# Where the second expert step's routing and its first values stand in a one-core decoder step

## The chip, the cores and the metric

The kernel runs on one core of one Trainium2 chip. The metric is the device time of one execution in microseconds. Three runs of the kernel before gave 2838.07, 2838.53 and 2838.80 us, a median of 2838.53 us. The profile shown below is of one further execution.

## The reference, cut to what matters

The reference computes one layer of a convolutional decoder for 256 prompt tokens and 32 sample tokens. Its last part is a mixture of 16384 small experts. Each token gets a query, `q = u @ w_q`, and for each of 8 heads two halves of the query are scored against 128 keys each; the best 16 pairs name 16 experts:

```
q = (ub @ w_q).reshape(PEER_BLOCK, N_PEER_HEADS, 2, D_SUBKEY)
s = jnp.einsum('thpk,hpnk->thpn', q, sub_keys)
v, i = lax.top_k(s, TOPK)
...
eid = (i1 * N_KEYS + i2).reshape(PEER_BLOCK, N_PEER_HEADS * TOPK)
act = jax.nn.gelu(jnp.einsum('td,tkd->tk', ub, peer_u[eid]), approximate=False)
return jnp.einsum('tk,tkd->td', g * act, peer_v[eid])
```

So for every token and head, 16 rows of `peer_u` (2048 numbers, 8 KB) are dotted with the token, and 16 rows of `peer_v` are summed with the weights that come out. After that come a residual and a layer norm.

## The kernel before, in words

The kernel first computes the layer's matrix products, with weights streamed from memory, and then the experts.

**The products.** Each weight matrix is read in groups of 512 columns; a group is eight units of 128 x 2 x 512 numbers (512 KB). A unit goes through four hands. SP loads it into one of four `raw` buffers (L382), once DVE has finished the unit four before. ACT rounds it into `wH` (L906, function `weights` of the scalar block), once it has landed and PE has finished the unit four before. DVE writes the rest into `wL` (L1325, function `weights` of the vector block) and counts `lo_ready`. PE then runs 24 matmuls for it (L610, L612, L614). The last product is the query product with `w_q`: four groups i of eight units u, 32 units, named here (i, u). After group 0 the first two heads' scores are known early (`scFirst`); after group 3 PE scores all heads in three rounds (L792, L797) and ACT copies each round into `scores` (L1152), counting `scores_out` up to 4.

**The experts.** The work is 18 steps; a step is one head of one tile of 128 tokens (or a share of the samples). Of a step with routing `idxU` known, POOL gathers 16 rows per token from `peer_u`, one indirect DMA of 1 MB for each k, into `uRing` (u rows, `gather_u`, L475), and DVE dots each with the tokens (L1770). ACT applies gelu and the softmax's exponential (L1190, L1191), DVE makes the weights (`weigh`, L1756 to L1759), ACT makes a diagonal matrix of each weight (L1198), and PE adds up the value rows (L859), which POOL gathered from `peer_v` into the four buffers of `vRing` (`gather_v`, L482). A value buffer is free for row k+4 when PE has finished row k (`v_done`); a u buffer when DVE has finished its dot (`dot_done`). POOL's list for step s is written out: u row k of step s, then value k of step s-1, for k from 0 to 15; it is one queue, so whatever waits in it holds what is behind it. `vRing` lies where the queries lie, so no value may be asked for before the last scores are copied (`scores_out` at 4).

**The first step's dots inside the query product.** Step 0 is special. Its routing is made during the query product: `early_candidates(0)` behind unit (1, 4) and `first_choice` (which calls `choose(0)`) behind (1, 5). Its 16 u rows go through three of the buffers (`FIRST_RING` = 3; `uRing[3]` holds the tokens), so POOL asks for row k when dot k-3 is done:

```
for k in range(TOPK):
    at_least(pool, dot_done, k - FIRST_RING + 1)
    pool.indirect_dma_start(uRing[first_slot(k)][:, :], None, peer_u, ...)
```

DVE runs the dots (`first_dot`, L1729) in its own list of the product, behind the units that `DOTS_AT` names (L1732): eleven of them, from (2, 2) to (3, 7). `early_candidates(1)` stands behind (2, 0) and `choose(1)`, which counts `idx_ready` to 2, behind (2, 4) (L1742 to L1745). The other five dots follow the product (L1826). Then come `weigh(0, 0)` and step 1. On POOL, step 1 is `step(1, 1, second=True)` (L485 to L499): it waits for `idx_ready` at 2, asks for u row 0, waits for `scores_out` at 4, asks for value 0, then u row 1, value 1, and so on.

Of the kernel before, what the change touches and what calls it, by code (L numbers as in the profile page):

```python
# [30 lines left out]
HEADS, NKEYS, TOPK = 8, 128, 16  # L31
# [5 lines left out]
UNITS = 8  # L37
# [35 lines left out]
SCORE_ROUNDS = [(0, 8), (8, 8), (16, 2)]  # L73


def at_least(eng, sem, value):

    if isinstance(value, int):
        if value > 0:
            eng.wait_ge(sem, value)  # L80
    else:
        eng.wait_ge(sem, value)


def at_least_apart(eng, sem, value):

    at_least(eng, sem, value)
    if not isinstance(value, int):
        eng.nop(nofuse=True)
# [26 lines left out]
def hybrid_step(nc, x_prompt, x_sample, state_a, state_b, c_prompt, c_sample, w_mod, b_mod, w_in,  # L116
# [3 lines left out]
    with ExitStack() as ctx:  # L120
# [5 lines left out]
        def sem(name):  # L126
            return ctx.enter_context(nc.semaphore(name))
# [157 lines left out]
        scores_out = sem("scores_out")  # L285
# [4 lines left out]
        idxv_ready = sem("idxv_ready")  # L290
# [34 lines left out]
        def first_slot(k):  # L325

            return (k + 2) % FIRST_RING
# [76 lines left out]
        def _(pool):  # L404
# [67 lines left out]
            def gather_u(s, par_, k):  # L472

                at_least_apart(pool, dot_done, TOPK * s + k - 3)
                pool.indirect_dma_start(uRing[k % 4][:, :], None, peer_u,  # L475
                                        bass.IndirectOffsetOnAxis(ap=idxU[:, par_, k:k + 1], axis=0))\
                    .then_inc(u_in[k % 4], 16)

            def gather_v(s, par_, k):

                at_least_apart(pool, v_done, TOPK * s + k - 3)
                pool.indirect_dma_start(vRing[:, k % 4, :], None, peer_v,  # L482
                                        bass.IndirectOffsetOnAxis(ap=idxV[:, par_, k:k + 1], axis=0))\
                    .then_inc(v_in[k % 4], 16)

            def step(s, par_, second=False):

                at_least_apart(pool, idx_ready, s + 1)
                for k in range(TOPK):
                    if second and k < FIRST_RING:  # L490
                        pool.wait_ge(dot_done, TOPK + k - 2)
                    if second and k == FIRST_RING:
                        pool.wait_ge(u2_taken, 2)
                    gather_u(s, par_, k)
                    if k == 0:
                        if second:
                            pool.wait_ge(scores_out, 1 + len(SCORE_ROUNDS))
                        at_least_apart(pool, idxv_ready, s)
                    gather_v(s - 1, 1 - par_, k)  # L499


            pool.wait_ge(side_out, 3)
# [9 lines left out]
            with pool.Fori(1, STEPS // 2) as i:  # L512
                step(2 * i, 0)
                step(2 * i + 1, 1)
# [706 lines left out]
        def _(dve):  # L1221
# [100 lines left out]
            def weights(c, u):  # L1322

                at_least_apart(dve, hi_ready, UNITS * c + u + 1)
                V.tensor_tensor(wL[:, u % RING], raw[:, u % RING], wH[:, u % RING].bitcast(F32),  # L1325
                                ALU.subtract).then_inc(lo_ready, 1)
# [316 lines left out]
            def top16(vals, src, spare, index):  # L1643

                jobs = list(zip(vals, src, spare, index))
                for v, a, b, x in jobs:
                    chain.link(V.max(v[:, 0:8], a))
                for v, a, b, x in jobs:
                    chain.back(len(jobs) - 1)
                    chain.link(V.max_index(x[:, 0:8], v[:, 0:8], a))  # L1650
                    chain.link(V.match_replace(b, v[:, 0:8], a, LOWEST))
                chain.all()
                for v, a, b, x in jobs:
                    chain.link(V.max(v[:, 8:16], b))
                chain.all()
                for v, a, b, x in jobs:
                    chain.link(V.max_index(x[:, 8:16], v[:, 8:16], b))
                chain.all()
# [5 lines left out]
            def candidates():  # L1664

                top16([top[:, 0, :], top[:, 1, :]], [sc0[:, 0, :], sc0[:, 1, :]],
                      [sc1[:, 0, :], sc1[:, 1, :]], [topIx[:, 0, :], topIx[:, 1, :]])
                chain.link(V.tensor_scalar(topIxF[:, 0, :], topIx[:, 0, :], float(NKEYS), None, ALU.mult))
                chain.link(V.tensor_copy(topIxF[:, 1, :], topIx[:, 1, :]))
                chain.all()  # L1670
                for out, src in ((cand, top), (candId, topIxF)):
                    o = 0
                    for i, r, n in BLOCKS:
                        chain.link(V.tensor_tensor(
                            out[:, o:o + r * n].rearrange("p (r n) -> p r n", r=r),
                            src[:, 0, i:i + r].unsqueeze(2).broadcast_to((P, r, n)),
                            src[:, 1, 0:n].unsqueeze(1).broadcast_to((P, r, n)), ALU.add))
                        o += r * n
                chain.all()

            def choose(par_):

                top16([best[:, par_, :]], [cand[:, :]], [cand2[:, :]], [pos[:, :]])
                chain.link(V.tensor_copy(posF[:, :], pos[:, :]))
                chain.link(V.tensor_scalar(negMax[:, par_:par_ + 1], best[:, par_, 0:1], -1.0, None, ALU.mult))
                chain.all()
                chain.link(V.tensor_tensor(onehot[:, :, :], iotaF[:, :].unsqueeze(1).broadcast_to((P, TOPK, NCAND)),
                                           posF[:, :].unsqueeze(2).broadcast_to((P, TOPK, NCAND)), ALU.is_equal))
                chain.all()
                chain.link(V.tensor_tensor(onehot[:, :, :], onehot[:, :, :],  # L1690
                                           candId[:, :].unsqueeze(1).broadcast_to((P, TOPK, NCAND)), ALU.mult))
                chain.all()
                chain.link(V.reduce_sum(eidF[:, :], onehot[:, :, :], AX.X))
                chain.all()
                V.tensor_copy(idxU[:, par_, :], eidF[:, :]).then_inc(idx_ready, 1)
# [16 lines left out]
            def early_candidates(s):  # L1712
                dve.wait_ge(scores_out, 1)
                chain.link(V.tensor_copy(sc0[:, :, :], scFirst[:, s, :, :]))
                chain.all()
                candidates()
# [7 lines left out]
            def first_dot(k):  # L1724
                if k == 0:
                    dve.wait_ge(u2_taken, 1)
                dve.wait_ge(u_in[first_slot(k)], 16 * (k // FIRST_RING + 1))
                row = uRing[first_slot(k)][:, :]
                V.scalar_tensor_tensor(out=row, in0=row, scalar=1.0, in1=uRing[3][:, :], op0=ALU.mult, op1=ALU.mult,  # L1729
                                       accum_out=dots[:, 0, k:k + 1]).then_inc(dot_done, 1)  # L1730

            DOTS_AT = [(2, 2), (2, 3), (2, 5), (2, 6), (2, 7), (3, 0), (3, 2), (3, 3), (3, 5), (3, 6), (3, 7)]  # L1732
            for i in range(NG):
                for u in range(AHEAD if i == 0 else 0, UNITS):
                    weights(C_OUT + 3 * NG + i, u)
                    if (i, u) == (1, 0):
                        constants()
                    if (i, u) == (1, 4):
                        early_candidates(0)
                    if (i, u) == (1, 5):  # L1740
                        first_choice()
                    if (i, u) == (2, 0):  # L1742
                        early_candidates(1)
                    if (i, u) == (2, 4):
                        choose(1)  # L1745
                    if (i, u) in DOTS_AT:
                        first_dot(DOTS_AT.index((i, u)))
            chain.restart()
# [4 lines left out]
            def weigh(s, par_):  # L1753

                at_least_apart(dve, act_done, 2 * (s + 1))
                chain.link(V.reciprocal(exInv[:, :], exSum[:, :]))  # L1756
                chain.link(V.tensor_tensor(ex[:, :], ex[:, :], gel[:, :], ALU.mult))
                chain.all()
                V.tensor_scalar(wts[:, par_, :], ex[:, :], exInv[:, :], None, ALU.mult).then_inc(wts_ready, 1)  # L1759
                at_least_apart(dve, wts_ready, s + 1)  # L1760
                at_least_apart(dve, idxv_ready, s + 1)
# [63 lines left out]

            for k in range(len(DOTS_AT), TOPK):  # L1826
                first_dot(k)
            weigh(0, 0)
            dve.wait_ge(u2_taken, 2)
            dve.wait_ge(scores_out, 1 + len(SCORE_ROUNDS))  # L1830
# [88 lines left out]
```

## Time and profile before

| | us |
|---|---|
| median of three runs | 2838.53 |
| the profiled execution, its own time | 2833.33 |
| its span (first to last instruction) | 2831.4 |
| PE busy in the span | 2383.7 (84%) |
| DVE busy | 1742.4 (62%) |
| POOL busy | 854.2 (30%) |
| ACT busy | 654.6 (23%) |

The profile gives times within the span, in us from its start. The engines are PE (matrix), DVE (vector), ACT (scalar), POOL and SP; POOL and SP also issue DMAs. "DMA share" is the mean busy share of the 16 DMA engines and GB/s what they moved. A wait in square brackets behind an instruction is the idle time of its engine just before it, with what ended it. The query product runs from about 1278 to 1387 us, the experts from about 1324 to 2808 us.

### The profile page before, as it was taken

To read this page: it belongs to the slowest core of one execution; us is meant where nothing else is said; L and a number is where in the kernel's file an instruction comes from. 1 tells how busy PE (TensorE), PEld (TensorE's weight loads), DVE (VectorE), ACT (ScalarE), POOL (GpSimd) and SP (SyncE) were. 2 spreads that over 40 slices of the span, in tenths; PEclk is the share of its full clock that TensorE was granted. 3 is DMA by queue.
4 is the path that set the end of the run, shared out by engine and by line. 5 is a ranking of instruction groups with operands and counts; after the bars stand their busy time and mean duration, and the time that the engine had idled before them with its cause. 6 is when DMAs were issued, how large, how long until landed. Compare 5 with 4: busy or idle time off the path is not lost.

```text
span 2831.4 us, 36954 instructions
## 1 busy us (share of the span) xinstructions
PE 2383.7 (84%) x13736; PEld 1675.7 (59%) x13736; DVE 1742.4 (62%) x3163; ACT 654.6 (23%) x911; POOL 854.2 (30%) x804
## 2 busy tenths in 40 slices
PE   6899999999999999989797777777777777777775
PEld 2499999999999999979742322222222322222222
DVE  2258768768789554547755555555675755555545
ACT  1142333333333453436420111111101101111011
POOL 3212110110110000000454445454344545455442
PEclk9899999999999999999999999999999999999998
DMA  9977775785774655545899999999999999999996
GB/s 305 329 260 268 241 274 197 235 285 185 245 254 138 198 179 178 176 128 185 337 422 422 422 422 421 421 422 422 422 422 418 393 422 422 422 422 422 422 422 285
DMA packets 210206, 910.30 MB, mean 321 GB/s; under 512 B 18918, under 2 KB 18918, under 8 KB 134950
## 3 DMA queue, kind: packets, MB, share of 16 engines
q0 software_dynamic: 112448, 713.35, 62.2%
q1 hardware_dynamic: 97611, 194.98, 21.4%
q8 instruction: 95, 1.56, 0.2%
q14 instruction: 52, 0.42, 0.0%
HBM read 902.09 MB, written 7.86 MB: 321 GB/s over the span
## 4 chain that ended last, share of the span: by engine, by line
PE 48%; DMA 35%; DVE 9%; issue 5%; POOL 1%; ACT 1%; POOLq 0%; DVEq 0%; SPq 0%; ACTq 0%
DMA vRing<-in_peer_v,idxV 22%; PE ps L610 12%; PE ps L614 12%; PE ps L612 12%; DMA uRow<-in_peer_u,idxU 9%; PE ps L859 7%; DMA modRing<-in_w_mod 2%; PE ps L635 2%; DVE uRow L1770 2%; DVE acc L1402 1%; DVE wL L1325 1%; PE ps L585 1%; DMA raw<-in_w_q 1%; DMA uRow<-in_peer_v,idxV 1%; POOL vRing L482 1%
## 5 line engine op out<-in xcount | busy, mean ns | idle before, releaser
L859 PE MATMUL ps<-vRing,diag 128*128 128x512 f32 x2176 | 1009.3, 608 | 348.5 <-DMA vRing<-in_peer_v,idxV 324.8
L859 PEld LDWEIGHTS ps<-vRing,diag 128*128 128x128 f32 x2176 | 397.3, 192 | 955.8 <-issue 842.7
L610 PE MATMUL ps<-actH,wH 128*128 128x288 f32 x2816 | 846.7, 301 | 21.2 <-DVE actL L1297 18.0
L612 PE MATMUL ps<-actL,wH 128*128 128x288 f32 x2816 | 834.6, 296 | 0.0
L614 PE MATMUL ps<-actH,wL 128*128 128x288 f32 x2816 | 831.8, 295 | 0.0
L1325 DVE TENSOR_TENSOR wL<-raw,wH 128x1024 fp32r<-128x1024 f32 x352 | 428.7, 1223 | 347.4 <-ACT wH L906 345.7
L610 PEld LDWEIGHTS ps<-actH,wH 128*128 128x128 f32 x2816 | 530.8, 188 | 48.0 <-issue 32.7
L906 ACT ACTIVATE wH<-raw 128x1024 fp32r<-128x1024 f32 x352 | 372.4, 1060 | 719.9 <-PE ps L614 637.7
L614 PEld LDWEIGHTS ps<-actH,wL 128*128 128x128 f32 x2816 | 533.3, 189 | 0.0
L612 PEld LDWEIGHTS ps<-actL,wH 128*128 128x128 f32 x2816 | 531.7, 189 | 0.1
L482 POOL DMA_INDIRECT vRing<-in_peer_v,idxV x272 | 326.8, 1202 | 481.5 <-PE ps L859 438.6
L1770 DVE SCALAR_TENSOR_TENSOR uRow<-uRow,u2Last 128x2048 f32<-128x2048 f32 x128 | 292.2, 2291 | 237.7 <-DMA uRow<-in_peer_u,idxU 234.3
L475 POOL DMA_INDIRECT uRow<-in_peer_u,idxU x272 | 332.7, 1223 | 221.5 <-DVE uRow L1770 139.9
L1770 DVE SCALAR_TENSOR_TENSOR uRow<-uRow,u2First 128x2048 f32<-128x2048 f32 x112 | 255.5, 2291 | 211.7 <-DMA uRow<-in_peer_u,idxU 207.8
L1402 DVE SCALAR_TENSOR_TENSOR acc<-gluP,wAg,acc 128x256 f32<-128x256 f32 x480 | 230.2, 480 | 0.0
L435 POOL DMA_DIRECT2D restRing<-in_w_mod x128 | 90.4, 711 | 461.9 <-PE ps L635 451.9
L1190 ACT ACT_TABLE_LOAD x18 | 23.1, 1283 | 860.2 <-DVE uRow L1770 860.1
L1402 DVE SCALAR_TENSOR_TENSOR acc<-gluS,wAg,acc 128x32 f32<-128x32 f32 x480 | 118.4, 247 | 0.0
L1770 DVE SCALAR_TENSOR_TENSOR uRow<-uRow,ps 128x2048 f32<-128x2048 f32 x32 | 72.9, 2286 | 51.0 <-DMA uRow<-in_peer_u,idxU 50.1
L1198 ACT ACTIVATE diag<-ident,wts 128x128 f32<-128x128 f32 x288 | 86.1, 387 | 13.3 <-DVE wts L1759 10.1
L585 PE MATMUL ps<-modRing,siluC 128*32 128x512 f32 x256 | 45.2, 789 | 31.8 <-DMA modRing<-in_w_mod 31.8
L417 POOL DMA_DIRECT2D modRing<-in_w_mod x64 | 45.5, 717 | 83.9 <-PE ps L585 82.8
(231 smaller groups left out, 1087.2 us busy)
## 6 DMA issues: line engine op xcount, KB each, us to landing
raw<-in_w_in SPq DMA_DIRECT2D x224, 512.0 KB, 4.2
restRing<-in_w_mod POOLq DMA_DIRECT2D x128, 512.0 KB, 6.9
modRing<-in_w_mod POOLq DMA_DIRECT2D x64, 512.0 KB, 8.4
raw<-in_w_b_out SPq DMA_DIRECT2D x32, 512.0 KB, 3.7
raw<-in_w_a_out SPq DMA_DIRECT2D x32, 512.0 KB, 4.1
raw<-in_w_o SPq DMA_DIRECT2D x32, 512.0 KB, 3.8
raw<-in_w_q SPq DMA_DIRECT2D x32, 512.0 KB, 4.4
uRow<-in_peer_u,idxU POOLq DMA_INDIRECT x288, 16.3
```

The costliest lines, as they stand in the source:

```text
L435: pool.dma_start(restRing[:, v % MRING], w_mod_v[:, k:k + 2, col:col + 512])\
L475: pool.indirect_dma_start(uRing[k % 4][:, :], None, peer_u, bass.IndirectOffsetOnAxis(ap=idxU[:, par_, k:k + 1], axis=0))\
L482: pool.indirect_dma_start(vRing[:, k % 4, :], None, peer_v, bass.IndirectOffsetOnAxis(ap=idxV[:, par_, k:k + 1], axis=0))\
L610: nc.tensor.matmul(out, wh, actH[:, kc, :], start=(kc == 0), stop=False, skip_group_check=True)
L612: nc.tensor.matmul(out, wh, actL[:, kc, :], start=False, stop=False, skip_group_check=True)
L614: mm = nc.tensor.matmul(out, wl, actH[:, kc, :], start=False, stop=(kc == NCH - 1), skip_group_check=True)
L859: mm = nc.tensor.matmul(ps[:, 4 + n, :], diag[:, k, :], vRing[:, k % 4, n * 512:(n + 1) * 512], start=(first and k == 0), stop=True, skip_ ...
L906: nc.scalar.activation(wH[:, u % RING], raw[:, u % RING], ACT.Copy).then_inc(hi_ready, 1)
L1198: nc.scalar.activation(diag[:, k, :], ident[:, :], ACT.Copy, scale=wts[:, par_, k:k + 1]).then_inc(diag_ready, 1)
L1325: V.tensor_tensor(wL[:, u % RING], raw[:, u % RING], wH[:, u % RING].bitcast(F32), ALU.subtract).then_inc(lo_ready, 1)
L1402: chain.link(V.scalar_tensor_tensor(out=out, in0=src, scalar=w, in1=out, op0=ALU.mult, op1=ALU.add))
L1770: V.scalar_tensor_tensor(out=row, in0=row, scalar=1.0, in1=u2_of(t), op0=ALU.mult, op1=ALU.mult, accum_out=dots[:, par_, k:k + 1]).then_in ...
```

## The change: what it does

- `DOTS_AT` becomes the fifteen units from (2, 1) to (3, 7), without a gap, so dots 0 to 14 run inside the query product, and dot 15 behind it.
- `early_candidates(1)` and `choose(1)` leave the query product and run on DVE behind dot 15, ahead of `weigh(0, 0)`.
- On POOL, step 1 begins with the waits for `scores_out` at 4 and `idxv_ready` at 1 and asks for values 0 to 3 of step 0; only then it waits for `idx_ready` at 2. Behind u row k of step 1 stands value k+4 (until k is 11); u rows 12 to 15 stand alone. Later steps are as before.

```diff
             def step(s, par_, second=False):
 
+                if second:
+                    pool.wait_ge(scores_out, 1 + len(SCORE_ROUNDS))
+                    pool.wait_ge(idxv_ready, s)
+                    for k in range(4):
+                        gather_v(s - 1, 1 - par_, k)
                 at_least_apart(pool, idx_ready, s + 1)
                 for k in range(TOPK):
                     if second and k < FIRST_RING:
...
                     gather_u(s, par_, k)
-                    if k == 0:
-                        if second:
-                            pool.wait_ge(scores_out, 1 + len(SCORE_ROUNDS))
+                    if k == 0 and not second:
                         at_least_apart(pool, idxv_ready, s)
-                    gather_v(s - 1, 1 - par_, k)
+                    if not second:
+                        gather_v(s - 1, 1 - par_, k)
+                    elif k + 4 < TOPK:
+                        gather_v(s - 1, 1 - par_, k + 4)
...
-            DOTS_AT = [(2, 2), (2, 3), (2, 5), (2, 6), (2, 7), (3, 0), (3, 2), (3, 3), (3, 5), (3, 6), (3, 7)]
+            DOTS_AT = [(2, u) for u in (1, 2, 3, 4, 5, 6, 7)] + [(3, u) for u in range(UNITS)]
...
-                    if (i, u) == (2, 0):
-                        early_candidates(1)
-                    if (i, u) == (2, 4):
-                        choose(1)
                     if (i, u) in DOTS_AT:
                         first_dot(DOTS_AT.index((i, u)))
...
             for k in range(len(DOTS_AT), TOPK):
                 first_dot(k)
+            early_candidates(1)
+            choose(1)
             weigh(0, 0)
```

## Rows read from the trace of the kernel before

**Rows 1.** Stretches: from:to, its length, busy per engine, clock, DMA share, GB/s.
```profile
1325.00:1345.00 20.00, 20.00 (x152) 20.00 (x151) 16.43 (x50) 6.00 (x7) 5.91 (x5) 1.00 0.96 365
1345.00:1355.00 10.00, 10.00 (x75) 9.74 (x74) 9.90 (x11) 4.85 (x5) 1.68 (x1) 1.00 0.71 230
1355.00:1375.00 20.00, 19.70 (x146) 19.22 (x145) 17.44 (x18) 5.26 (x5) 7.66 (x5) 1.00 1.03 404
1375.00:1390.00 15.00, 13.44 (x101) 12.93 (x101) 12.03 (x11) 3.25 (x3) 6.30 (x4) 1.00 0.68 239
1390.00:1400.00 10.00, 8.53 (x97) 7.78 (x95) 5.84 (x6) 6.17 (x5) 3.22 (x4) 1.00 0.98 360
1400.00:1410.00 10.00, 0.00 (x0) 0.00 (x0) 2.36 (x3) 9.85 (x19) 7.03 (x6) 0.71 0.98 383
1410.00:1500.00 90.00, 77.69 (x239) 38.23 (x240) 52.39 (x88) 22.11 (x42) 47.83 (x35) 0.94 1.01 422
1500.00:2215.00 715.00, 529.37 (x1140) 207.28 (x1139) 420.09 (x718) 73.07 (x191) 333.86 (x286) 0.99 1.01 421
```

**Rows 2.** Timeline, ACT: start, busy, line, operation, tiles, count, wait before it.
```profile
1327.41 1.06 ACT L906 ACTIVATE wH<-raw 128x1024 fp32r<-128x1024 f32 x1 [2.13 <-PE ps L614]
1330.61 1.06 ACT L906 ACTIVATE wH<-raw 128x1024 fp32r<-128x1024 f32 x1 [2.14 <-PE ps L614]
...
1386.77 1.13 ACT L1131 ACTIVATE cyT<-ps 128x1152 f32<-128x1152 f32 x1 [5.74 <-PE ps L614]
...
1395.71 2.37 ACT L1152 ACTIVATE scores<-ps 128x2048 f32<-128x2048 f32 x2 [2.01 <-PE ps L797]
```

**Rows 3.** Timeline, DVE, the product's end and step 1's first dots.
```profile
1326.72 0.28 DVE L1714 COPY sc<-scFirst 128x256 f32<-128x256 f32 x1
...
1330.99 2.36 DVE L1325 TENSOR_TENSOR wL<-raw,wH 128x1024 fp32r<-128x1024 f32 x2
1333.39 2.29 DVE L1729 SCALAR_TENSOR_TENSOR uRow<-uRow,uRow 128x2048 f32<-128x2048 f32 x1
...
1343.34 0.21 DVE L1647 MAX8 best<-cand 128x8 f32<-128x54 f32 x1
...
1348.27 1.22 DVE L1325 TENSOR_TENSOR wL<-raw,wH 128x1024 fp32r<-128x1024 f32 x1
...
1409.94 0.16 DVE L1756 RECIPROCAL exInv<-exSum 128x1 f32<-128x1 f32 x1 [7.16 <-ACT ex L1191]
...
1417.99 2.29 DVE L1770 SCALAR_TENSOR_TENSOR uRow<-uRow,u2First 128x2048 f32<-128x2048 f32 x1 [0.61 <-DMA uRow<-in_peer_u,idxU]
```

**Rows 4.** Line 507, the first step's u gathers: their landing.
```profile
DMA to landing us min/median/max: 5.6/8.8/11.8
```

**Rows 5.** DMA queues from 1327 to 1380 us: packets, MB, share.
```profile
q0 software_dynamic: 1616, 11.80, 55.2%
q1 hardware_dynamic: 3718, 7.16, 39.3%
```

**Rows 6.** DMA queues from 1330 to 1337 us: packets, MB, share.
```profile
q0 software_dynamic: 313, 2.30, 79.1%
q1 hardware_dynamic: 307, 0.60, 22.0%
```

**Rows 7.** Timeline, POOL, the turn from the first step to the second.
```profile
1396.06 0.94 POOL L475 DMA_INDIRECT uRow<-in_peer_u,idxU  x1 [3.61 <-issue]
1398.35 1.32 POOL L482 DMA_INDIRECT vRing<-in_peer_v,idxV  x1 [1.35 <-ACT scores L1152]
...
1401.22 2.36 POOL L482 DMA_INDIRECT vRing<-in_peer_v,idxV  x1 [0.30 <-issue]
...
1416.60 1.59 POOL L482 DMA_INDIRECT vRing<-in_peer_v,idxV  x1 [0.62 <-PE ps L859]
```

**Rows 8.** Line 482, the four value gathers issued from 1396 to 1410 us: their landing.
```profile
DMA to landing us min/median/max: 7.0/9.8/12.8
```

**Rows 9.** Timeline, PE, the first value row of step 0.
```profile
1410.98 5.35 PE L859 MATMUL ps<-vRing,diag 128*128 128x512 f32 x8 [11.37 <-ACT diag L1198]
```

## The prediction

> **What bounds the kernel now.** I read the windows first. From 1410 us to the end the DMA engines are full: share 1.01 at 422 and 421 GB/s [rows 1], while PE is busy 529 of 715 us and DVE 420. The expert steps move a fixed number of 1 MB rows, so their end is the moment at which the transfers become full, plus bytes divided by rate. One row takes 1.049 MB / 421 GB/s = 2.5 us. What can be won or lost is the time in which the engines idle before 1410. The reader should see in rows 1 where that is: against 421 GB/s the six stretches lose 2.7, 4.5, 0.8, 6.5, 1.5 and 0.9 us, 16.8 us in all. Then I read the timelines of ACT, DVE, POOL and PE through the turn from the query product to the experts [rows 2, 3, 7, 9], because these name the waits that let the next transfer start. The end of the product, when ACT takes the last group from PE, is T = 1386.8 [rows 2].
>
> **The change part by part.**
>
> *DVE's list in the product.* It loses `early_candidates(1)` (1326.7 to 1331.0, 4.3 us) and `choose(1)` (1343.3 to 1348.3, 4.9 us) and gains four dots of 2.3 us [rows 3]: 9.2 against 9.2, no more work. But each unit from (2, 1) on now has a dot behind its weights: 1.2 + 2.3 = 3.5 us a unit, while PE needs 3.2 (one unit of `wH` to the next is 3.20 us, each released by PE) [rows 2, 3]. DVE's list is in order: a dot whose row is late holds the next unit's weights, and so PE.
>
> *The new end of the product, T'.* Not sooner than PE can: the unit released at 1330.5 still has 17 units in front of its end, 1330.5 + 17 x 3.2 = 1384.9. For the rows: three are in flight, and a row takes 8.8 us from issue to landing (median, 5.6 to 11.8) [rows 4], the dot 2.3 and POOL's answer some 0.3, so one dot each 11.4 / 3 = 3.8 us. Dot 0 starts at 1333.4 as before [rows 3] (its row is asked for at the same time). Dot 13 stands ahead of the last unit's weights: 1333.4 + 13 x 3.8 = 1382.8, then 2.3 for the dot, 1.2 for the weights, 3.2 for PE: T' = 1389.5. By bytes instead: 14 rows (14.7 MB) and the 7.2 MB of `w_q` that move between 1327 and 1380 [rows 5], at the 404 GB/s of the mixed stretch [rows 1], are 54 us; 1381.1 + 6.7 = 1387.8. I take 1389, 2.2 us later than now. Bounds: 1385 (PE's pace, or DVE's 3.5) and 1396 (10.3 us a row, halfway from the median to the longest).
>
> *Routing of step 1 behind dot 15.* 9.2 us on DVE, at nothing: row 15 is asked for when dot 12 is done, about 1381.3, and lands at 1390.4, some T' + 1; dot and routing are done by T' + 12.5. POOL gets to it only after four values (T' + 16.6, below), and DVE's weights wait for ACT's exponential, now after 7.2 us of idleness [rows 3], that is until T + 23.1. If that cover went, each microsecond would push step 1's u rows.
>
> *POOL.* Now u row 0 of step 1 goes out at 1396.06, as soon as the last dots free a buffer, and rows and values then alternate; eight are out before POOL meets a wait for PE [rows 7]. With the change nothing is asked for between row 15 and the last score copy. That copy ends at 1398.1 = T + 11.3 [rows 2], and value 0 goes out at T + 11.6 [rows 7]. It hangs on the product's end alone, so I carry it to T'. Four values follow, 0.94 + 0.30 us each [rows 7], then u row 0, and then POOL stands at value 4, which needs PE's first value row. That one comes at T + 29.8 (1416.6) [rows 7]: PE starts at 1411.0 behind ACT's diagonal and takes 5.4 us [rows 9]. ACT's list up to there is not changed, so it stays at T' + 29.8. Queued behind this wait are u rows 1, 2 and 3, which now go out without it. SP's queue is not passed by anything.
>
> *The sum.* A value asked for with little queued lands after 7.0 us [rows 8]. Value 0 lands at T' + 18.6, the fifth transfer (u row 0) 4 x 2.5 later, at T' + 28.6. The sixth, value 4, is asked for only at T' + 29.8 and lands at T' + 36.8; from there they follow each other. Now the seventh transfer of the turn (u row 3, the fourth dot of step 1) lands at 1418.0 [rows 3], so the sixth at 1415.5. With T' = 1389 the sixth lands at 1425.8: **10.3 us later**, and full transfers to the end carry that to the last instruction. A second count by idle time: 2.7 at the start, 1.8 in the mixed stretch, 15.2 between row 15's landing (T' + 0.9) and the first value's bytes (T' + 16.1), 5.7 before value 4's bytes: 25.4 against 16.8, 8.6 more. I keep 10.3.
>
> The price of a landing is bounded by the shortest u gather, 5.6, and their median, 8.8 [rows 4]; I take 7.0, the row nearest to the case. The Trainium skill ("DMA: Bandwidth & Descriptors", section "Anatomy of one DMA") has a gather from this queue at about 2.0 us plus bytes over 436 GB/s, an estimate of 4.4 us for 1 MB; no landing in these rows is that short, and by it the sum would be 7.7 instead of 10.3.
>
> The profiled execution took 2833.3 us (span 2831.4), 5.2 under the median of the runs, 2838.5. The sum gives 2843.6 for a profiled execution, and 2838.5 + 10.3 = **2848.8** on the median.
>
> **The rivals.**
>
> *The second pause does not open.* If the first value row on PE is done by about T' + 24, value 4 joins the queue in time and only the first gap counts: the first transfer lands at T' + 18.6 = 1407.6 against 1403.0 now (1418.0 less six times 2.5), +4.6, or 2843.1; with T' at 1384.9 it is +0.5. For it: DVE's weights come earlier if ACT does. Against: PE's 11.4 us of idleness ends by ACT's diagonal [rows 9], and nothing leaves ACT's list. Chance 0.11. The experts could also make the pause good later, if something but transfers set their end (no change, 2838.5); 1.01 over 715 us speaks against it [rows 1]. Chance 0.03.
>
> *Faster: the product's pauses are won and the turn's gap stays short.* Now 4.5 and 6.5 us are lost at 1345 to 1355 and 1375 to 1390 [rows 1], and fifteen even dots would fill these. Of 16.8 us idle now, 4.5 stay at the start and in the mixed stretch. To win 5.7 the two gaps of the turn may hold 6.6 us at most: row 15 would have to land after T' + 9.5, with no second pause. A gap of 5.6 would give 2838.5 - 6.7 = 2831.8. Against: row 15 is asked for two units ahead of the product's end, so it lands near T'. Chance 0.06.
>
> *The rows starve the weights.* While both have work waiting, `w_q` moves 0.60 MB in 7 us beside 2.30 MB of rows [rows 6], 86 GB/s or 6.1 us a unit. Thirteen units at this pace from 1327 on would end at 1406, T' at 1413 and the kernel 34 us later (2873); half of it gives 2856. Against: no dot runs ahead of its unit's weights, so late weights stop the rows; over longer stretches `w_q` got 7.2 of 19 MB [rows 5]. Chance 0.07. The Trainium skill (the same page, section "Queues, rings and completion order") says that a DMA engine goes round the queues that have work, a packet each; by that rule this share would last as long as both wait, and the 313 and 307 packets agree [rows 6].
>
> **How the numbers follow.** The forecast, both gaps, has 0.73. Its own range is T' from 1385 to 1396 (-4.0 to +7.0) and the landing from 5.6 to 8.8 (-1.4 to +1.8): 2848.8 - 5.4 = 2843.4 to 2848.8 + 8.8 = 2857.6. The rival without the second pause (2839 to 2843.1) is half inside if the range goes down to 2841.0; both upper ends together are unlikely, so I give 2841.0 to 2857.0. A measurement of this kernel can tell about 0.2%, 5.7 us. Slower by more: the forecast and the starved weights, 0.80. Within: the missing second pause and a made-good pause, 0.14. Faster: 0.06.
>
> **What the changed profile would show.** Right: the last product matmul near 1389, fifteen dots at 3.5 to 4 us each; DMA share near zero for about 15 us between the last u row and the first value; L482 ahead of L475 on POOL; a second dip about 30 us behind the product's end, ended by PE's first value row; then 421 GB/s again, and a span near 2842. Wrong: a product that ends by 1385 or after 1396, a turn without one of the two dips, a share under 1.0 later in the steps, or DVE's routing, not the scores, as what releases POOL.

## The result and the profile after

The changed kernel takes 2847.4 us in the median of 8 runs (2845.96 to 2851.45) against 2838.93 us for the kernel before (8 runs, 2835.48 to 2841.31). The ratio is 1.0039, with an interval of 1.003 to 1.0047: 11 us slower (8.5 to 13.3). The two medians alone lie 8.5 us apart, the low end of that. The forecast was 10.3 slower.

The profiled execution after took 2851.45 us with a span of 2849.5, 18.1 more than before. Not all of that is the change. Its first u gather goes out at 1329.31, where before it was 1324.12; the changed lines come behind that point, so 5.2 us of the 18.1 were lost ahead of them, and 12.9 us lie behind it. That the 5.2 are not the change's work shows in the other runs: with the same code ahead, their first u gather goes out anywhere from 1321.0 to 1329.7. Times after are read below less 5.2 where they are set against times before.

The windows of the changed kernel, in the columns of [rows 1]:

```profile
1330.00:1350.00 20.00, 20.00 (x152) 20.00 (x151) 13.43 (x12) 6.79 (x7) 8.80 (x6) 1.00 0.95 367
1350.00:1385.00 35.00, 31.61 (x228) 30.30 (x227) 30.34 (x27) 10.46 (x10) 13.96 (x9) 1.00 1.00 392
1385.00:1396.00 11.00, 10.30 (x74) 9.63 (x73) 9.41 (x9) 1.06 (x1) 2.81 (x2) 1.00 0.73 284
1396.00:1411.00 15.00, 10.99 (x116) 10.01 (x114) 11.04 (x45) 8.62 (x6) 2.36 (x3) 1.00 0.09 21
1411.00:1424.00 13.00, 3.33 (x4) 1.50 (x5) 0.47 (x3) 12.37 (x33) 2.33 (x3) 0.63 0.93 381
1424.00:1431.00 7.00, 7.00 (x29) 4.03 (x28) 2.39 (x3) 2.82 (x5) 1.89 (x2) 0.95 0.38 131
1431.00:1441.00 10.00, 10.00 (x37) 5.18 (x36) 2.30 (x2) 0.86 (x1) 6.74 (x6) 1.00 0.96 355
1441.00:1500.00 59.00, 48.26 (x158) 23.65 (x156) 33.82 (x66) 7.91 (x5) 25.79 (x21) 1.00 1.01 422
1500.00:2230.00 730.00, 533.71 (x1152) 208.98 (x1152) 431.55 (x732) 76.99 (x202) 348.95 (x294) 0.99 1.01 422
```

The pauses inside the product are gone: from 1330 to 1385 the engines move 367 and 392 GB/s where [rows 1] had a hole at 230. In their place stand two holes: 15 us at 21 GB/s behind the product, and 7 us at 131. Against 421 GB/s the seven stretches up to 1441 lose 2.6, 2.4, 3.6, 14.3, 1.2, 4.8 and 1.6 us, 30.5 in all, where before it was 16.8: 13.7 more idle time. From 1441 on the transfers are as full as before.

The POOL timeline shows who makes the holes (before: [rows 7]):

```profile
1329.31 1.30 POOL L513 DMA_INDIRECT uRow<-in_peer_u,idxU  x1 [70.84 <-DVE idxU L1701]
...
1388.50 1.68 POOL L513 DMA_INDIRECT uRow<-in_peer_u,idxU  x1 [2.36 <-DVE uRow L1735]
1408.03 0.94 POOL L482 DMA_INDIRECT vRing<-in_peer_v,idxV  x1 [17.85 <-ACT scores L1158]
...
1413.00 0.94 POOL L475 DMA_INDIRECT uRow<-in_peer_u,idxU  x1 [0.30 <-issue]
1426.58 0.95 POOL L482 DMA_INDIRECT vRing<-in_peer_v,idxV  x1 [12.64 <-PE ps L865]
...
1431.77 0.94 POOL L482 DMA_INDIRECT vRing<-in_peer_v,idxV  x1 [2.99 <-PE ps L865]
```

POOL waits 17.9 us for the score copies with nothing asked for behind row 15, then 12.6 us at value 4 for PE's first value row, with u rows 1 to 3 behind it, and 3.0 us more at value 5.

ACT and DVE, as in [rows 2, 3]:

```profile
1396.45 1.13 ACT L1137 ACTIVATE cyT<-ps 128x1152 f32<-128x1152 f32 x1 [9.04 <-PE ps L620]
```

```profile
1338.36 2.29 DVE L1735 SCALAR_TENSOR_TENSOR uRow<-uRow,uRow 128x2048 f32<-128x2048 f32 x1 [3.44 <-DMA uRow<-in_peer_u,idxU]
...
1389.46 2.29 DVE L1735 SCALAR_TENSOR_TENSOR uRow<-uRow,uRow 128x2048 f32<-128x2048 f32 x1
1391.68 1.22 DVE L1331 TENSOR_TENSOR wL<-raw,wH 128x1024 fp32r<-128x1024 f32 x1
...
1407.49 0.18 DVE L1701 CAST idxU<-eidF 128x16 uint32<-128x16 f32 x1
1419.62 0.16 DVE L1758 RECIPROCAL exInv<-exSum 128x1 f32<-128x1 f32 x1 [11.96 <-ACT ex L1197]
1424.43 2.29 DVE L1772 SCALAR_TENSOR_TENSOR uRow<-uRow,u2First 128x2048 f32<-128x2048 f32 x1 [4.30 <-DMA uRow<-in_peer_u,idxU]
...
1435.39 2.29 DVE L1772 SCALAR_TENSOR_TENSOR uRow<-uRow,u2First 128x2048 f32<-128x2048 f32 x1 [8.57 <-DMA uRow<-in_peer_u,idxU]
...
1447.45 2.29 DVE L1772 SCALAR_TENSOR_TENSOR uRow<-uRow,u2First 128x2048 f32<-128x2048 f32 x1 [2.65 <-DMA uRow<-in_peer_u,idxU]
```

The product ends at 1396.45, less 5.2 at 1391.3, 4.5 later than before. The stretch that shows this without any shift of the start, from the first u gather to the copy of the last query group, is 67.1 us after (1329.31 to 1396.45) and 62.7 before. The reader should see in the last rows that DVE waits for rows, not for ACT. Inside the product, dot 0 to dot 13 takes 51.1 us, 3.9 a dot.

How late the transfers are can be counted by their number in the turn. The fifth is u row 0, whose dot starts at 1424.43; before, the fifth landed at 1413.0 (the seventh of [rows 3], less twice 2.5, an estimate): 6.2 us later when the 5.2 are taken off. The sixth, value 4, lands 5.8 us behind its issue, at 1432.4: 11.7 later. The eighth, value 5, lands 8.3 behind its issue, at 1440.1: 14.4 later. At the end of the span it is 12.9; some 1.5 us come back on the way, and which stretch gives them was not followed.

### The profile page after: what moved, and what is told of

It is laid out like the page before. It is cut to its first block, busy times and chain, and to the rows that moved or that the text cites. A ratio compares the mean times of both kernels' runs of the same rounds, so it can differ in the third digit from the quotient of the medians.

```text
span 2849.5 us, 36953 instructions
## 1 busy us (share of the span) xinstructions
PE 2384.7 (84%) x13736; PEld 1676.4 (59%) x13736; DVE 1742.3 (61%) x3163; ACT 654.8 (23%) x911; POOL 857.1 (30%) x804
## 4 chain that ended last, share of the span: by engine, by line
PE 48%; DMA 35%; DVE 9%; issue 5%; POOL 2%; ACT 1%; POOLq 0%; DVEq 0%; ACTq 0%
DMA vRing<-in_peer_v,idxV 22%; PE ps L616 12%; PE ps L620 11%; PE ps L618 11%; DMA uRow<-in_peer_u,idxU 10%; PE ps L865 7%; DMA modRing<-in_w_mod 2%; PE ps L641 2%; DVE uRow L1772 2%; DVE acc L1408 1%; PE ps L591 1%; DVE wL L1331 1%; POOL vRing L482 1%; DMA uRow<-in_peer_v,idxV 1%; POOL uRow L475 1%
## 5 line engine op out<-in xcount | busy, mean ns | idle before, releaser
L1772 DVE SCALAR_TENSOR_TENSOR uRow<-uRow,ps 128x2048 f32<-128x2048 f32 x32 | 72.8, 2286 | 51.1 <-DMA uRow<-in_peer_u,idxU 50.2
```

What stands on the lines that cost most here:

```text
L1772: V.scalar_tensor_tensor(out=row, in0=row, scalar=1.0, in1=u2_of(t), op0=ALU.mult, op1=ALU.mult, accum_out=dots[:, par_, k:k + 1]).then_in ...
```

## Experiments

The table holds all of them. "Stretch" is from the first u gather to the copy of the last query group, from each run's own timeline. "Rest" is from the first u gather to the end of the span, less that of the kernel before (1507.3 us). Both come from one profiled execution each. The changed kernel and the two runs below it have the same code in the product, and their stretches differ by 1.0 us: a smaller difference says nothing.

| run | stretch, us | rest, us over before | ratio to before (95%) |
|---|---|---|---|
| before | 62.7 | 0 | 1 |
| changed kernel | 67.1 | 12.9 | 1.0039 (1.003 to 1.0047) |
| POOL's list of before | 66.7 | 5.9 | 1.0022 (1.0012 to 1.0032) |
| rows 1 to 3 ahead of value 4 | 67.7 | 6.8 | 1.0013 (1.0004 to 1.0022) |
| fifteen dots alone | 68.8 | 9.5 | 1.0036 (1.0022 to 1.0049) |
| eleven dots, rest of the change | 60.8 | 5.6 | 1.0023 (1.0014 to 1.0033) |
| half rows and half dots | 60.8 | 7.1 | one execution, no ratio |
| half dots | 66.0 | 10.6 | one execution, no ratio |
| twelve dots, routing ahead | 62.6 | 1.6 | 1.0 (0.9989 to 1.0011) |
| eleven dots, rows ahead of value 4 | 60.8 | 2.0 | 1.0008 (0.9998 to 1.0018) |

**The pause before value 4: two ways to take it away.** First the changed kernel with POOL's list of before:

```diff
-                if second:
-                    pool.wait_ge(scores_out, 1 + len(SCORE_ROUNDS))
-                    pool.wait_ge(idxv_ready, s)
-                    for k in range(4):
-                        gather_v(s - 1, 1 - par_, k)
                 at_least_apart(pool, idx_ready, s + 1)
...
                     gather_u(s, par_, k)
-                    if k == 0 and not second:
+                    if k == 0:
+                        if second:
+                            pool.wait_ge(scores_out, 1 + len(SCORE_ROUNDS))
                         at_least_apart(pool, idxv_ready, s)
-                    if not second:
-                        gather_v(s - 1, 1 - par_, k)
-                    elif k + 4 < TOPK:
-                        gather_v(s - 1, 1 - par_, k + 4)
+                    gather_v(s - 1, 1 - par_, k)
```

> The changed kernel with POOL's list of step 1 as before: wait for the routing, u row 0, wait for the score copies, value 0, then row and value in turn. Dots and routing stay where the change put them. Theory (the second pause of the transfers, before value 4, comes from u rows 1 to 3 standing behind value 4's wait for PE): eight transfers are out before POOL meets PE, the pause of some 6 us about 25 us behind the product's end is gone together with the smaller one behind it, the one before the first value stays at some 15 us; 6 to 8 us faster than the changed kernel, still 3 to 6 us slower than before (ratio 1.001 to 1.002). Rival (PE's late start sets the pace there, the order is of no matter): no faster than the changed kernel, ratio near 1.004.

Then with the values still first, but u rows 0 to 3 ahead of value 4:

```diff
-                    elif k + 4 < TOPK:
-                        gather_v(s - 1, 1 - par_, k + 4)
+                    elif k >= 3:
+                        for n in ([4] if k == 3 else [k + 1] if k + 1 < TOPK else []):
+                            gather_v(s - 1, 1 - par_, n)
```

> The changed kernel, but u rows 1 to 3 of step 1 are asked for ahead of value 4; values 0 to 3 stay first. Theory: as in the run with POOL's list of before, within 1.5 us, since the same eight transfers are out before the wait for PE; ratio to before 1.001 to 1.002. Rival (values first, rows late is itself what costs, because step 1's dots start later): stays at 1.003 or more.

Windows of the run with POOL's list of before, then of the run with the rows ahead of value 4, each with the issue of value 4 behind them:

```profile
1396.00:1411.00 15.00, 10.62 (x113) 9.84 (x112) 11.03 (x45) 8.99 (x7) 2.56 (x3) 1.00 0.09 25
1411.00:1424.00 13.00, 3.71 (x5) 1.67 (x6) 4.58 (x7) 12.37 (x33) 6.47 (x7) 0.50 1.00 416
1424.00:1431.00 7.00, 7.00 (x29) 3.97 (x28) 4.33 (x5) 2.46 (x3) 3.36 (x3) 0.96 1.00 420
1431.00:1441.00 10.00, 10.00 (x36) 5.08 (x35) 4.63 (x5) 1.08 (x1) 6.97 (x6) 1.00 1.02 426
```

```profile
1426.36 1.14 POOL L482 DMA_INDIRECT vRing<-in_peer_v,idxV  x1 [1.07 <-PE ps L859]
```

```profile
1396.00:1411.00 15.00, 11.07 (x116) 10.08 (x114) 11.03 (x45) 8.54 (x6) 2.29 (x3) 1.00 0.08 17
1411.00:1424.00 13.00, 3.26 (x4) 1.51 (x5) 0.47 (x3) 12.37 (x32) 5.20 (x6) 0.61 1.00 415
1424.00:1431.00 7.00, 7.00 (x29) 3.98 (x28) 6.46 (x6) 2.89 (x5) 3.15 (x2) 0.99 1.01 426
1431.00:1441.00 10.00, 10.00 (x36) 5.08 (x35) 5.12 (x6) 1.05 (x1) 7.07 (x6) 1.00 1.01 423
```

```profile
1426.39 0.97 POOL L482 DMA_INDIRECT vRing<-in_peer_v,idxV  x1 [8.66 <-PE ps L866]
```

In both the first hole stays (25 and 17 GB/s) and the second is gone: 420 and 426 GB/s where the changed kernel moved 131, and with it the small dip behind. PE's first value row is done as late as ever (value 4 goes out at 1426.4 in both, 1426.6 in the changed kernel); eight transfers instead of five are out when POOL meets it. So the order of the issues is the cause, and not PE's late start alone. The ratios, 1.0022 and 1.0013, are 6.2 and 3.7 us over before, so by them 5 to 7 us of the change's 11 are this pause; the profiles (5.9 and 6.8 against 12.9) say 6 to 7. The medians, 6.1 and 5.6 over before against 8.5, say only 2 to 3, so its price is known less well than its cause. Between rows late and values first no difference shows: the intervals of the two runs overlap. The first run came out 0.0002 above its expected ratio.

**The dots alone, and all but the dots.** The first is the kernel before with the fifteen places:

```diff
-            DOTS_AT = [(2, 2), (2, 3), (2, 5), (2, 6), (2, 7), (3, 0), (3, 2), (3, 3), (3, 5), (3, 6), (3, 7)]
+            DOTS_AT = [(2, u) for u in (1, 2, 3, 4, 5, 6, 7)] + [(3, u) for u in range(UNITS)]
```

> The kernel before with the fifteen dot places alone; routing of step 1 stays inside the product and POOL's list as before. DVE has 9.2 us more to do inside the product. Theory (even dots hold the weights of the query product, and with them its end): the product ends 4 to 8 us later than before, the pause ahead of the first value is there with only u row 0 in it, the second pause is not; 2 to 7 us slower than before (1.001 to 1.0025). Rival (the dots only move transfers forward, their place costs nothing): the product ends as before and the kernel is 1 to 3 us faster.

The second is the changed kernel with this line turned back:

> The changed kernel with the eleven dot places of before: routing of step 1 behind all dots and POOL's new list stay. Theory: the product ends no later than before (DVE has 9.2 us less inside it), rows 12 to 15 fill the time up to the first value, so there is no first pause, but u row 0 waits for the routing until some 1410 us and the second pause is there; 4 to 7 us slower than before (1.0015 to 1.0025). Rival (all of the loss comes from the first pause): within 2 us of before.

With the dots alone the stretch is 68.8 us, 6.1 longer than before, and the kernel 10.2 us slower by the runs, more than expected (2 to 7). The rival, that dots only move transfers forward, falls. What was not expected is a second dip, of 100 GB/s for 10 us (2.4 us):

```profile
1394.00:1410.00 16.00, 12.57 (x127) 11.58 (x126) 2.98 (x4) 8.04 (x6) 1.87 (x2) 1.00 0.25 77
1410.00:1430.00 20.00, 9.76 (x28) 5.18 (x29) 9.57 (x12) 15.38 (x36) 10.38 (x7) 0.66 1.00 405
1430.00:1440.00 10.00, 10.00 (x34) 4.94 (x33) 3.48 (x3) 0.39 (x1) 7.33 (x6) 1.00 0.92 321
```

Row 0 goes out early here, at 1392.1, and lands after 6.0 us, 9.5 us ahead of value 0's issue at 1407.6. So seven transfers, not eight, bridge the time to PE's first value row, which would explain the dip; no run tests it.

With the eleven dots the stretch is 60.8 us, 1.8 shorter than before and 6.3 shorter than after. The product ends earlier than it did before the change, for the routing, the only difference inside it, is gone from DVE's list; still the kernel is 1.0023 slower. Its windows:

```profile
1400.00:1405.00 5.00, 2.25 (x19) 1.82 (x17) 3.88 (x13) 5.00 (x4) 2.63 (x2) 1.00 0.01 5
1405.00:1415.00 10.00, 0.22 (x1) 0.25 (x2) 8.15 (x38) 9.28 (x22) 3.56 (x4) 0.64 0.97 369
1415.00:1425.00 10.00, 10.00 (x32) 5.25 (x33) 2.44 (x3) 5.94 (x15) 2.83 (x2) 0.85 0.68 255
```

The first pause is 5 us, not 15 (expected was none), and the second is there. The rival, that all of the loss is the first pause, falls: this run loses 6.5 us with a third of it.

**What holds the product: DVE's own time or the rows.** Two kernels on the changed one. In one step 0's dots run over half of each row:

```diff
-                V.scalar_tensor_tensor(out=row, in0=row, scalar=1.0, in1=uRing[3][:, :], op0=ALU.mult, op1=ALU.mult,
+                V.scalar_tensor_tensor(out=row[:, 0:D // 2], in0=row[:, 0:D // 2], scalar=1.0, in1=uRing[3][:, 0:D // 2], op0=ALU.mult, op1=ALU.mult,
```

> The changed kernel with step 0's dots over 1024 of the 2048 numbers; rows are gathered whole, so half of each dot is left out and step 0's values come out different. DVE has 17 us less to do inside the product. Theory (rows and weights share the transfers: 1.57 MB a unit, 3.75 us at 420 GB/s): the stretch from the first u gather to the copy of the last query group falls by 2 us at most, from 67.1 to 65 or 66. Rival (DVE's own time of 3.4 us a unit sets the pace): it falls to the 61 us that PE allows.

In the other the gathers are halved too:

```diff
-                pool.indirect_dma_start(uRing[first_slot(k)][:, :], None, peer_u,
+                pool.indirect_dma_start(uRing[first_slot(k)][:, 0:D // 2], None, peer_u.rearrange("n (h d) -> (n h) d", h=2),
```

> The changed kernel with step 0's u gathers cut to 4 KB per token (0.5 MB each, of other rows) and its dots cut to the same 1024 numbers; step 0's values come out different, and half of its u rows is left out. Read against the run with half dots alone. From the first u gather to the copy of the last query group the changed kernel takes 67.1 us and the kernel before 62.7. Theory (the rows in flight hold DVE's list): a row lands in 6 to 7 us, one unit takes PE's 3.2 us, the stretch falls to 60.5 to 62 us. Rival (the list holds itself up by its waits and hand-overs, whatever the rows): 65 us or more.

Halving the dots takes DVE from 2.29 to 1.22 us a dot, some 16 us in all, and wins 1.1 us of the stretch (66.0), hardly more than the spread of equal products: DVE waits instead, 13.3 us for rows and 12.0 for the rounding of weights on ACT, which itself waits 37.8 us for the loads of `w_q`. Halving the rows as well brings 60.8, the same as with eleven dots and some 2 us under before. So the bytes in flight set the product's end, through DVE's list: late rows hold it, and so do weights that share the transfers with them. The DVE groups of the two runs, half dots first (count, busy, mean ns, then the wait for the row):

```profile
L1735 DVE SCALAR_TENSOR_TENSOR uRow<-uRow,uRow 128x1024 f32<-128x1024 f32 x14 | 17.1, 1223 | 13.3 <-DMA uRow<-in_peer_u,idxU 13.3
```

Its waits for the weights (who waited for whom: us in total, times, longest):

```profile
ACT wH L912 <- DMA raw<-in_w_q: 37.8, 13, 6.4
...
DVE wL L1331 <- ACT wH L912: 12.0, 7, 3.6
```

And with half rows:

```profile
L1735 DVE SCALAR_TENSOR_TENSOR uRow<-uRow,uRow 128x1024 f32<-128x1024 f32 x16 | 19.5, 1221 | 5.1 <-DMA uRow<-in_peer_u,idxU 5.0
```

**Both terms taken back, and a try for a gain.** Eleven dots and the rows ahead of value 4 together (the two edits above):

> The changed kernel with the eleven dot places of before and u rows 1 to 3 of step 1 asked for ahead of value 4; routing stays behind dot 15 and values 0 to 3 first. Theory (the later product end and the pause before value 4 are the two terms): the product ends 2 us ahead of before, the first pause is some 5 us, u row 0 still waits for the routing, the pause before value 4 shrinks to 1 or 2 us; 1 to 4 us slower than before (1.0003 to 1.0015). Rival (routing behind the dots costs by itself): as with the eleven dots alone, 1.002 or more.

The ratio is 1.0008, 2 us over before and within what the runs can tell from none. So routing behind the dots and values first cost nothing more that these runs can tell. They are not free of pauses: the hole ahead of value 0 is still 5 us at 25 GB/s, and here u row 0 does wait for the routing, 5.1 us, with only a small dip behind:

```profile
1395.00:1400.00 5.00, 2.67 (x23) 2.24 (x21) 4.81 (x13) 5.00 (x4) 2.22 (x2) 1.00 0.06 25
...
1410.00:1415.00 5.00, 4.88 (x8) 2.19 (x9) 0.00 (x0) 4.40 (x16) 2.35 (x3) 0.65 0.93 310
```

```profile
1408.30 0.94 POOL L475 DMA_INDIRECT uRow<-in_peer_u,idxU  x1 [5.08 <-DVE idxU L1702]
```

The second kernel is the one before, with routing of step 1 gathered at (2, 0) and (2, 1), twelve dots, and two u rows ahead of the scores:

```diff
-                    if k == 0:
-                        if second:
+                    if second:
+                        if k == 1:
                             pool.wait_ge(scores_out, 1 + len(SCORE_ROUNDS))
-                        at_least_apart(pool, idxv_ready, s)
-                    gather_v(s - 1, 1 - par_, k)
+                            pool.wait_ge(idxv_ready, s)
+                            for n in range(2):
+                                gather_v(s - 1, 1 - par_, n)
+                        if k > 1:
+                            gather_v(s - 1, 1 - par_, k)
...
-            DOTS_AT = [(2, 2), (2, 3), (2, 5), (2, 6), (2, 7), (3, 0), (3, 2), (3, 3), (3, 5), (3, 6), (3, 7)]
+            DOTS_AT = [(2, u) for u in (2, 3, 4, 5, 7)] + [(3, u) for u in (0, 1, 2, 4, 5, 6, 7)]
...
-                    if (i, u) == (2, 4):
+                    if (i, u) == (2, 1):
                         choose(1)
```

> The kernel before with routing of step 1 moved together to units (2, 0) and (2, 1), twelve dots from (2, 2) on with gaps at (2, 6) and (3, 3), and u rows 0 and 1 of step 1 asked for ahead of the score copies. Theory (only time in which the transfers idle can be won, and no more of it is open than the product's end allows): the pauses inside the product shrink, the product ends within 1 us of before, 0 to 3 us faster than before, which these runs can hardly tell from none (0.999 to 1.000). Rival (the 11 us lost inside the product before can be won): 6 us or more faster.

The stretch is that of before (62.6) and the ratio 1.0. No version beats the kernel before; a larger gain from the product's pauses was not found here.

## Why the prediction was right, step by step

- *The bound.* Right: 1.01 and 422 GB/s behind the turn, and what was idle ahead of it is what the kernel lost (13.7 us more idle time, 12.9 in the span).
- *T'.* The way was right, the size short: 2.2 us were forecast, 4.5 measured (4.1 and 5.0 in the two runs with the same product). Of the 2.3 in between, 0.5 is the choice of 1389 over the 1389.5 of the walk by rows, and 1.7 the pace: 3.9 us a dot instead of 3.8 (rows landed after 9.0 us in the median, 8.8 before). The reason given, that a late row holds DVE's list, shows in DVE's waits for rows inside the product, 0.7 us before and 9.8 after (below), and the half-dots run bears it out: with some 16 us less to do on DVE the product ended hardly sooner.
- *Routing at nothing.* Right: it is done at 1407.5, 0.5 us ahead of value 0 and 5.5 ahead of u row 0, and DVE then idles 12 us until ACT's exponential.
- *Value 0 at T' + 11.6, value 4 at T' + 29.8.* Right: 11.6 and 30.1 (1408.03 and 1426.58 less 1396.45).
- *A landing of 7.0 us.* Too long: value 0 took 5.7, value 4 5.8, so each pause is 1.2 to 1.3 us shorter than forecast. The 7.0 was a value of before, asked for 2.3 us behind u row 0, which had not landed yet [rows 7, 8]; here the queue was empty. The lower bound, 5.6, was the row of the nearest case.
- *"From there they follow each other."* Wrong. Value 5 waits for PE's second value row; u row 1 is there at 1435.4 and value 5 only at 1440.1, where 2.5 us would have done. This third pause adds 2.7 us (11.7 to 14.4), a term that the sum lacked.
- *The sum.* 10.3 forecast; 12.9 in the profile and 11 (8.5 to 13.3) by the runs. The short T' and the missing third pause add 5, the long landing and the 1.5 us that came back take off 2.7; the rest is value 4's 0.3 (30.1 for 29.8). The mechanism was right, but that the sum came within 1 us of the runs is in part luck: errors of 5 us one way and 2.7 the other.
- *The rivals.* No missing second pause, no gain, and no weights starved as far as feared: the product ended 4.5 us later, not 24. They did come late, though: between 1330 and 1380 a load of `w_q` landed after 10.3 us in the median, 8.9 before.

DVE's waits for step 0's rows inside the product, before (1325 to 1386) and after (1330 to 1396):

```profile
DVE uRow L1729 <- DMA uRow<-in_peer_u,idxU: 0.7, 2, 0.4
```

```profile
DVE uRow L1735 <- DMA uRow<-in_peer_u,idxU: 9.8, 7, 3.4
```

The landings that these points rest on, of values 0, 4 and 5 in this order, and of step 0's u rows:

```profile
DMA to landing us min/median/max: 5.7/5.7/5.7
```

```profile
DMA to landing us min/median/max: 5.8/5.8/5.8
```

```profile
DMA to landing us min/median/max: 8.3/8.3/8.3
```

```profile
DMA to landing us min/median/max: 7.6/9.0/11.6
```

## What to carry to other kernels

Where full transfers set the end, count bytes in flight at each hand-over: a transfer moved forward is worth nothing if the queue behind it then runs empty. In a hand-written issue list, look at what stands behind each wait; here three rows behind one value cost 5 to 7 us by the ratios, and their order was free to change. And work put between the weights of a running product must fit the transfers too, not only the engine that does it.

## What the hardware showed unexpected

Gathers of 1 MB into an empty queue landed after 5.7 and 5.8 us in the changed kernel; of sixteen 0.5 MB gathers the shortest took 4.3 us. The difference, some 1.4 us for 0.5 MB, leaves about 4.3 us - 1.4 us = 2.9 us that do not shrink with the size: an estimate from three landings, two of 1 MB and the shortest of 0.5 MB. The Trainium skill ("DMA: Bandwidth & Descriptors", section "Anatomy of one DMA") puts that part at about 2.0 us. These landings do not agree with it: the estimate is 0.9 us longer.

The last row is that of the half-rows run, its sixteen gathers:

```profile
DMA to landing us min/median/max: 4.3/7.0/8.7
```
